# Sums of tokens on GpSimd in seven buffers, scores that wait piece by piece, and eight more raw slots

**Profiler page.** How to read it: one execution, slowest core, us unless ns; L and a number is a source line. 1 busy time by engine, 2 the same in 40 slices (tenths; PEclk the granted TensorE clock), 3 DMA queues, 4 the chain that set the end, 5 groups by cost and what they waited for, 6 DMA issues and landing times.

```text
span 964.5 us, 13212 instructions; the slowest of 8 cores (958.7 to 964.5 us)
## 1 busy us (share of the span) xinstructions
PE 938.2 (97%) x5297; PEld 902.9 (94%) x5297; DVE 607.7 (63%) x828; ACT 493.1 (51%) x687; POOL 29.2 (3%) x32
## 2 busy tenths in 40 slices
PE   8999599999999999999999999999999999999997
PEld 7999599999999999999999999999999998778785
DVE  5975476658653567676678455654332357887887
ACT  6745164456622536456364455444221335779875
POOL 0044100000000000000000000000000000000000
PEclk9999799999999999999999999999999999999999
DMA  9673333434532206456240455546442338429995
GB/s 285 210 217 141 131 118 122 131 110 117 146 88 66 66 2 196 131 172 199 68 130 2 132 148 142 146 134 199 126 131 88 109 120 297 159 88 274 322 324 213
DMA packets 39660, 144.74 MB, mean 150 GB/s; under 512 B 4912, under 2 KB 5296, under 8 KB 39088
## 3 DMA queue, kind: packets, MB, share of 16 engines
q1 hardware_dynamic: 37008, 134.97, 45.2%
q0 software_dynamic: 2304, 8.39, 2.5%
q10 hardware_dynamic: 288, 0.55, 0.3%
HBM read 139.17 MB, written 4.72 MB: 149 GB/s over the span
## 4 chain that ended last, share of the span: by engine, by line
PE 76%; DMA 9%; DVE 7%; ACT 4%; POOL 3%; issue 1%; SPq 0%; DVEq 0%; ACTq 0%; POOLq 0%
PE bank L841 21%; PE bank L843 20%; PE bank L842 20%; PE bank L1026 4%; PE bank L1024 4%; PE bank L1025 4%; DMA w_raw<-in_w_units 4%; DMA left<-in_x_units 2%; DMA x_rest_in<-in_x_rest 2%; DVE w_cut_lo L1594 1%; DMA left_sums<-left 1%; PE bank L1205 1%; ACT w_cut_late_hi L1299 1%; ACT w_cut_hi L1299 1%; DVE w_cut_late_lo L1594 1%
## 5 line engine op out<-in xcount | busy, mean ns | idle before, releaser
L1593 DVE TENSOR_TENSOR w_cut_lo<-w_raw,w_cut_hi 128x1024 fp32r<-128x1024 f32 x119 | 151.1, 1273 | 100.7 <-ACT w_cut_hi L1299 100.7
L1299 ACT ACTIVATE w_cut_hi<-w_raw 128x1024 fp32r<-128x1024 f32 x119 | 124.4, 1051 | 62.3 <-PE bank L843 33.9
L841 PE MATMUL bank<-h_win_hi,w_cut_hi 128*128 128x384 f32 x216 | 73.3, 339 | 0.0
L842 PE MATMUL bank<-h_win_lo,w_cut_hi 128*128 128x384 f32 x216 | 72.8, 337 | 0.0
L843 PE MATMUL bank<-h_win_hi,w_cut_lo 128*128 128x384 f32 x216 | 72.8, 337 | 0.0
L1025 PE MATMUL bank<-b_part_lo,w_cut_hi 128*128 128x384 f32 x184 | 62.1, 337 | 0.0
L1026 PE MATMUL bank<-b_part_hi,w_cut_lo 128*128 128x384 f32 x184 | 62.1, 337 | 0.0
L1024 PE MATMUL bank<-b_part_hi,w_cut_hi 128*128 128x384 f32 x184 | 62.1, 337 | 0.0
L841 PE MATMUL bank<-hT_hi,w_cut_hi 128*128 128x384 f32 x180 | 60.7, 337 | 0.4 <-DVE hT_lo L1594 0.4
L843 PE MATMUL bank<-hT_hi,w_cut_lo 128*128 128x384 f32 x180 | 60.5, 336 | 0.0
L842 PE MATMUL bank<-hT_lo,w_cut_hi 128*128 128x384 f32 x180 | 60.5, 336 | 0.0
(11 more groups left out here) (397 smaller groups left out, 2697.8 us busy)
## 6 DMA issues: line engine op xcount, KB each, us to landing
w_raw<-in_w_units SPq DMA_DIRECT2D x163, 512.0 KB, 4.3
w_late<-in_w_units SPq DMA_DIRECT2D x40, 512.0 KB, 10.1
w_raw<-left_sums SPq DMA_DIRECT2D x16, 512.0 KB, 4.0
w_raw<-in_x_units SPq DMA_DIRECT2D x12, 512.0 KB, 3.8
left<-in_x_units POOLq DMA_DIRECT2D x8, 512.0 KB, 7.6
left_sums<-left POOLq DMA_DIRECT2D x8, 512.0 KB, 3.5
x_rest_in<-in_x_rest SPq DMA_DIRECT2D x2, 1280.0 KB, 16.1
w_cut_in<-in_w_units SPq DMA_DIRECT2D x4, 512.0 KB, 5.0
```

The lines of the kernel that those rows point to most:

```text
L841: pe.matmul(dst, stat[0], mov[0], start=first, stop=False)
L842: pe.matmul(dst, stat[0], mov[1], start=False, stop=False)
L1299: act.activation(unit(u, slice(None))[0], raw(u), ACT.Copy, scale=1.0 if scale is None else scale) \
L1593: return dve.tensor_tensor(dst, src, hi.bitcast(f32), ALU.subtract)
```

**Starting point.**

- time, median of 3 runs: 967.51 us (966.53 to 967.78)
- the profiled execution's own time: 966.29 us
- its span, slowest core (5): 964.5 us
- spans of the cores: 958.7 to 964.5 us, mean granted clock 0.992 to 0.997
- TensorE busy: 938.2 us (97%)
- VectorE, ScalarE, GpSimd busy: 607.7, 493.1, 29.2 us
- SyncE waits for GpSimd's last store: 31.6 us, once
- ScalarE waits for GpSimd's last store: 9.9 us, once, up to 102.57 us of the span
- last of the three sums of x ends, GpSimd's first load is issued: 41.9 us, 42.5 us
- one sum of GpSimd, and from one to the next: about 2.4 us, 3.3 us
- shares of the chain of waits: TensorE 76%, DMA 9%, VectorE 7%, ScalarE 4%, GpSimd 3%

**Reference program.**

```python
def layer(x, layer):                       # two layers, x is 1024 tokens x 1024 wide, float32
    h = rms_norm(x, g_pre_mix[layer])
    if layer % 2 == 0:                     # 4 heads, q and k 256 wide, v 512 wide
        h = retention_mixer(h, w_in_ret, w_out_ret, log_decay_fwd, log_decay_bwd)
    else:                                  # 16 query heads, 4 key heads, 64 wide, |t-s| <= 128
        h = windowed_gqa_mixer(h, w_in_attn, w_out_attn, sink)
    x = x + rms_norm(h, g_post_mix[layer])
    h = squared_relu_mlp(rms_norm(x, g_pre_mlp[layer]), w_up[layer], w_down[layer])
    return x + rms_norm(h, g_post_mlp[layer])

# retention, what the chunked scans add up to, per head (forward s <= t, backward s > t):
#   o[t] = sum_s decay(t, s) * (q[t] . k[s]) * v[s];   out = (silu(g) * rms(o)) @ w_out
# attention: softmax over the band of 3 blocks of 128 with ALiBi and a sink column
# mlp: relu(h @ w_up) ** 2 @ w_down, hidden width 4096
```

**Patch.** GpSimd works with seven buffers (three over `y`, one extra, three over the upper part of an operand) that have a semaphore each for loads and for stores. Its first four loads are issued after the first of the three sums of x, the loads for the second half between the sums of the first half, and the second half no longer waits for all the stores of the first. The engines that waited for all eight stores on one semaphore wait for each buffer's. The scores of a head wait for the key piece that their block of columns lies in, at blocks 0, 3 and 5, instead of for all three pieces at block 0. Eight raw slots for the last stage are added over buffers that are free by then, each with the job after which it may be loaded, and the ring's order is set so that the new slots follow the first ten loads of the late stage.

```diff
--- before.py
+++ after.py
@@ -226,37 +226,43 @@
 DIRECT = [U["AO", b] for b in range(PLAIN_UNITS, KT)] + [U["UP1", 0, c] for c in range(DIRECT_UP)]
 
 
-def raw_slot(u):
-    if u in DIRECT:
-        return RAW + LATE_RAW + RAW + DIRECT.index(u)
-    return u % RAW if u < FIRST_LATE else RAW + ring_place(u) % (LATE_RAW + RAW)
...
+EXTRA_RAW = (("QT", 1), ("QT", 1), ("PT", 3, 2), ("PT", 3, 2), ("PV", 2), ("PV", 2), ("PV", 2), ("PV", 3))
+LATE_SLOTS = [RAW + i for i in range(LATE_RAW + RAW)]
+EXTRA_SLOTS = [LATE_SLOTS[-1] + 1 + i for i in range(len(EXTRA_RAW))]
+RING = [*LATE_SLOTS[1:6], *EXTRA_SLOTS[0:2], *LATE_SLOTS[6:8], *EXTRA_SLOTS[2:7], LATE_SLOTS[8], LATE_SLOTS[0],
+        EXTRA_SLOTS[7]]
+
+
+def raw_homes():
+
+    homes, turn = [], 0
+    first = LATE_SLOTS + LATE_SLOTS[:1]
+    for u in range(len(UNITS)):
+        if u < FIRST_LATE:
+            homes.append(u % RAW)
+        elif u in DIRECT:
+            homes.append(EXTRA_SLOTS[-1] + 1 + DIRECT.index(u))
+        else:
+            homes.append(first[turn] if turn < len(first) else RING[(turn - len(first)) % len(RING)])
+            turn += 1
+    return homes
+
+
+RAW_SLOT = raw_homes()
 
 
...
@@ -503,6 +509,7 @@
     sd = sb("sd", [P, KT], f32)
     factor = sb("factor", [P, KT], f32)
     table = sb("table", [P, 2], f32)
+    row_at = at[0]
     row = sb("row", [P, WIN], f32)
     acc = sb("acc", [P, WIN], f32)
     sq = sb("sq", [P, 2, WIN], f32)
@@ -538,8 +545,9 @@
                 for i in range(2)] for pr in range(PAIRS)]
     t_part = [sb(f"t_part{pr}", [P, 4, WIN], f32, extra0 if pr == 0 else arena + 4 * part_bytes) for pr in range(PAIRS)]
     gates = [gated, t_part[0], gated, sb("gated3", [P, 4, WIN], f32, mask0)]
-    left = [sb(f"left{i}", [P, UNIT], f32, (y_at, y_at + 4 * UNIT, y_at + 8 * UNIT, operand0 + 4 * KT * WIN, extra0)[i])
-            for i in range(5)]
+    left = {name: sb(f"left_{name}", [P, UNIT], f32, offset) for name, offset in
+            [(f"y{i}", y_at + 4 * i * UNIT) for i in range(3)] + [("extra", extra0)]
+            + [(f"a{i}", operand0 + 4 * KT * WIN + 4 * i * UNIT) for i in range(3)]}
     x_rest_in = sb("x_rest_in", [P, 2, KT, PIECE], f32, operand0)
 
 
@@ -577,6 +585,9 @@
     h1T = pair("h1T", [P, KT, P], operand0 + 8 * D)
     ff1T = pair("ff1T", [P, FB, P], attn0)
     ff_r = sb("ff_r", [P, 2, HALF], f32, y_at)
+    w_extra = [sb(f"w_extra{i}", [P, UNIT], f32, offset) for i, offset in enumerate(
+        [row_at, row_at + 4 * UNIT] + [operand0 + 4 * i * UNIT for i in (4, 5)] + [arena + 4 * i * UNIT for i in range(3)]
+        + [y_at + 4 * UNIT])]
     z_tok = sb("z_tok", [P, 2, HALF], f32, y_at + 8 * D)
     q_tok = [tmp[:, :, :].rearrange("p a t -> p (a t)")[:, half * HALF:(half + 1) * HALF] for half in range(2)]
     sums, total, sd_tok, inv_tok, sum_x, sd_x, inv_x = (tok[:, i:j] for i, j in ((0, 2), (2, 3), (3, 4), (4, 5), (5, 6),
...
@@ -603,7 +614,8 @@
     mask_half, mask_arg, mask_ready = sem("mask_half"), sem("mask_arg"), sem("mask_ready")
     q_ready, silu_ready = sem("q_ready"), sem("silu_ready")
     t_made, b_ready, ax_ready = sem("t_made"), sem("b_ready"), sem("ax_ready")
-    left_loaded, left_made, left_stored = sem("left_loaded"), sem("left_made"), sem("left_stored")
+    left_made = sem("left_made")
+    left_loaded, left_stored = ({name: sem(f"left_{what}_{name}") for name in left} for what in ("loaded", "stored"))
     sq_ready, sq_used = sem("sq_ready"), sem("sq_used")
     factor_ready = sem("factor_ready")
     xs_ready, xs_summed = sem("xs_ready"), sem("xs_summed")
@@ -670,7 +682,9 @@
         if u in DIRECT:
             kind, i, _, _ = SLOTS[CUT_SLOT[u]]
             return {"w_cut": w_cut_in, "behind": w_behind_in, "late": w_late_in}[kind][:, i, :]
-        slot = raw_slot(u)
+        slot = RAW_SLOT[u]
+        if slot in EXTRA_SLOTS:
+            return w_extra[EXTRA_SLOTS.index(slot)][:, :]
         if RAW <= slot < RAW + LATE_RAW:
             return w_late[:, slot - RAW, :]
         return w_raw[:, slot if slot < RAW else slot - RAW - LATE_RAW, :]
@@ -699,6 +713,11 @@
             eng.wait_ge(y_scaled, KT * (POST_ROWS.index(name) + 1))
         else:
             eng.wait_ge(evacuated[BANK[n]], EVACUATIONS[n])
+
+    def left_out(eng):
+
+        for name, count in (("y0", 1), ("y1", 2), ("extra", 1), ("a0", 1), ("a1", 1), ("a2", 2)):
+            eng.wait_ge(left_stored[name], 16 * count)
 
     def await_cut(eng, u):
 
@@ -764,6 +783,8 @@
                     sp.wait_ge(unit_read, READ_MIDWAY.index(before) + 1)
                 elif before is not None:
                     await_cut(sp, before)
+                elif RAW_SLOT[u] in EXTRA_SLOTS:
+                    job_ended(sp, JOB[EXTRA_RAW[EXTRA_SLOTS.index(RAW_SLOT[u])]])
                 elif u >= FIRST_LATE:
                     job_ended(sp, JOB["DOWN", KT - 1])
                 name = UNITS[u]
@@ -773,7 +794,7 @@
                     src = x_units[left_unit(LEFT[name[2]], name[3])]
                 else:
                     src = left_sums[LEFT_SUMS.index(name[2]), name[3]]
-                sp.dma_start(raw(u), src).then_inc(raw_loaded[raw_slot(u)], 16)
+                sp.dma_start(raw(u), src).then_inc(raw_loaded[RAW_SLOT[u]], 16)
 
             load(0)
             for i, (first, end) in enumerate(FIRST_LANES):
@@ -789,7 +810,7 @@
                 sp.dma_start(dst, src.partition_broadcast(P)).then_inc(params, 16)
             for u in range(4, len(UNITS)):
                 if UNITS[u] == ("X", 0, 1, 0):
-                    sp.wait_ge(left_stored, 16 * 8)
+                    left_out(sp)
                 if UNITS[u] == ("O", RH - 1, 1):
 
                     job_ended(sp, JOB["X", PAIRS - 1, STEPS - 1, 3])
@@ -814,26 +835,48 @@
             pool.memset(ones[:, :], 1.0).then_inc(consts, 1)
             pool.memset(eps_t[:, :], EPS).then_inc(consts, 1)
             pool.wait_ge(consts, CONSTS)
-            def store_left(t, count, buf, step):
-
-                pool.wait_ge(left_made, 4 * t + count)
-                pool.dma_start(left_sums[LEFT_SUMS.index(step), t], left[buf][:, :]).then_inc(left_stored, 16)
-
+            def load_left(name, block, t):
+
+                pool.dma_start(left[name][:, :], x_units[left_unit(block, t)]).then_inc(left_loaded[name], 16)
+
+            def await_left(name, count=1):
+
+                pool.wait_ge(left_loaded[name], 16 * count)
+
+            def combine_left(count, dst, in0, in1, op, step, t):
+
+                if count:
+                    pool.wait_ge(left_made, count)
+                pool.tensor_tensor(left[dst][:, :], left[in0][:, :], left[in1][:, :], op).then_inc(left_made, 1)
+                pool.wait_ge(left_made, count + 1)
+                pool.dma_start(left_sums[LEFT_SUMS.index(step), t], left[dst][:, :]).then_inc(left_stored[dst], 16)
+
+            pool.wait_ge(x_summed, 1)
+            for name, block in (("y0", (0, 0)), ("y1", (1, 0)), ("y2", (1, 1)), ("extra", (0, 1))):
+                load_left(name, block, 0)
+            await_left("y0")
+            await_left("y1")
+            combine_left(0, "a2", "y0", "y1", ALU.subtract, 4, 0)
             pool.wait_ge(x_summed, 3)
-            for t in range(2):
-                if t:
-                    pool.wait_ge(left_stored, 16 * 4)
-                for i, block in enumerate(((0, 0), (0, 1), (1, 0), (1, 1))):
-                    pool.dma_start(left[i][:, :], x_units[left_unit(block, t)]).then_inc(left_loaded, 16)
-                pool.wait_ge(left_loaded, 16 * 4 * (t + 1))
-                pool.tensor_tensor(left[4][:, :], left[0][:, :], left[2][:, :], ALU.subtract).then_inc(left_made, 1)
-                store_left(t, 1, 4, 4)
-                pool.tensor_tensor(left[2][:, :], left[2][:, :], left[3][:, :], ALU.add).then_inc(left_made, 1)
-                store_left(t, 2, 2, 3)
-                pool.tensor_tensor(left[0][:, :], left[2][:, :], left[0][:, :], ALU.subtract).then_inc(left_made, 1)
-                store_left(t, 3, 0, 1)
-                pool.tensor_tensor(left[1][:, :], left[1][:, :], left[0][:, :], ALU.subtract).then_inc(left_made, 1)
-                store_left(t, 4, 1, 5)
+            load_left("a0", (0, 0), 1)
+            load_left("a1", (1, 0), 1)
+            await_left("y2")
+            combine_left(1, "y1", "y1", "y2", ALU.add, 3, 0)
+            load_left("y2", (1, 1), 1)
+            combine_left(2, "y0", "y1", "y0", ALU.subtract, 1, 0)
+            await_left("extra")
+            combine_left(3, "extra", "extra", "y0", ALU.subtract, 5, 0)
+            pool.wait_ge(left_stored["y1"], 16)
+            load_left("y1", (0, 1), 1)
+            pool.wait_ge(left_stored["a2"], 16)
+            await_left("a0")
+            await_left("a1")
+            combine_left(4, "a2", "a0", "a1", ALU.subtract, 4, 1)
+            await_left("y2", 2)
+            combine_left(5, "a1", "a1", "y2", ALU.add, 3, 1)
+            combine_left(6, "a0", "a1", "a0", ALU.subtract, 1, 1)
```

(34 more changed lines are left out.)

**Effect.** The kernel now needs 0.65% more time.

With the change the kernel takes 973.66 us (median of 5 runs, 973.52 to 975.11) against 967.51 us of before (966.53 to 969.13): the ratio is 1.0065 with a 95% interval of 1.0036 to 1.0094, slower by 0.65%.

What follows compares the result with a forecast made beforehand. TensorE, busy 97% of the span, was taken to bound the kernel, so only its gaps and late thin stretches could shrink. 967.5 - 14 (gap, clock, kT_lo waits) - 4 (last stage) + 1 (VectorE) = 950.5; predicted 950 us, range 944 to 957.

Steps and rivals of the forecast that it cites:

- The gap at 95 us: TensorE's largest gap, ended by kT_lo: earlier GpSimd sums remove 10.8 us; with clock and other kT_lo waits, 14 us together.
- The allowance of 1 us for GpSimd meeting VectorE: GpSimd's denser sums meet VectorE's masks and key copies and may stretch them: 1 us taken off the gain.
- The last stage: From 900 to 957 us, a loss of some 5.6 us with DMA nearly full; eight more slots gain 4 us.
- the half clock behind a gap: Behind the 10.8 us gap the granted clock was 0.74 for 8 us: about 2 us more to gain.
- a way to end slower: Eight sums starve VectorE from 46 to 73 us, TensorE runs dry, last stage stays cut-bound: 970 us; slower given 0.03.

Runs made afterwards that it cites:

- the old ring: The change with GpSimd's first sum held until the first norm is through, and the ring of nine raw slots of before: 955.68 to 1067.28 us, no interval.
- the small standstill without sums: The change with the first sum held and three unused VectorE fills ahead of the first norm's factors: 959.25 us, ratio 0.9871; timed again, 959.88 to 1067.35 us.

**Why the prediction was wrong.**

**The outcome.** 950 us was forecast, with a range of 944 to 957 us, and 973.66 us measured: slower by 0.65%. The main cause of the measured outcome is TensorE's clock. In that timing 18 of 20 pairs of cores had a low mean clock (0.962 to 0.969), and their spans were 967.4 to 973.3 us; the profiled run shows where: from 66 to 68 us until 227 to 229 us all eight cores ran at 0.81 of full speed. The two pairs that were spared had 951.9 to 954.3 us in the same runs, with the same program. The stretch costs 16 to 18 us. Without it the change is some 10 us faster than before (956.6 to 958.2 us in a second timing, beside 968.0 and 968.4 us), with it 6 us slower. TensorE's busy time says the same: 954.9 us for 938.2, with equal instructions. What made the clock fall is shown only in part.

**The gap at 95 us** (10.8 us, GpSimd's sums late, ScalarE and then the scores behind them, and 2 us of half clock). Right: the last store is issued at 71.6 us for 99.2, and no wait for the keys' rests is left. Two steps of it were missed. 10.8 us was the worst core: over the eight cores the gap was 4.4 to 10.8 us, 6.8 in the mean. And the scores' waits by piece alone closed most of it, where the forecast put it down to GpSimd's earlier sums: with GpSimd's program put back, and its stores in the mean as late as ever, TensorE was idle there 0.2 to 5.1 us, 1.9 in the mean, and the kernel took 957.4 us for the 968.3 of before.

**The allowance of 1 us for GpSimd meeting VectorE.** This is the term that was mis-sized. On the worst core two operations of VectorE grew by 4.5 us together (0.49 to 2.62 us and 0.17 to 2.55 us), on the other seven one by some 2.1 us, ahead of the mask that the first norm's factors wait behind. TensorE stood 2.3 to 5.1 us there, for 0 to 2.0 us before, and seven of the eight cores then ran at half clock for 3.4 or 6.8 us. With the first sum held until the norm was through, and nothing else changed, the kernel took 953.0 us; at full clock the change took 956.6 to 958.2 us, on another occasion. So it is some 4 to 5 us, not 1. The row was at hand in the kernel before: the rest of a cut, 1.22 us by itself, that began while a sum of GpSimd ran,

```profile
87.22 2.71 DVE L1593 TENSOR_TENSOR w_cut_lo<-w_raw,w_cut_hi 128x1024 fp32r<-128x1024 f32 x1 [0.46 <-ACT w_cut_hi L1299]
```

and the short operations ahead of the mask stood in a chain for which TensorE already waited up to 2.0 us.

**The last stage** (4 us from eight more slots). Right in kind and too large: the chain over the last 96 us was a third DMA before,

```profile
by line: DMA w_raw<-in_w_units 35.5%; DVE w_cut_lo L1594 8.8%; DVE w_cut_late_lo L1594 6.2%; ACT w_cut_late_hi L1299 5.6%; ACT w_cut_hi L1299 5.5%; PE bank L841 3.9%; DVE w_cut_lo L1593 3.8%; ACT ff_r L1547 3.8%; DVE w_cut_behind_lo L1594 3
```

and over the last 94 us after it is TensorE's own:

```profile
by line: PE bank L886 30.5%; PE bank L885 30.2%; PE bank L884 30.2%; PE bank L1303 3.7%; DVE x_tok L1946 0.8%; ACT ff_r L1561 0.7%; DVEq L773 0.7%; DVE z_tok L1938 0.4%; issue 0.2%; DVE tok L1941 0.2%; DVE tok L1937 0.2%
```

but the slots had only 2.6 us to gain: the stage takes 102.4 us with them and 105.0 us with the old ring, mean of the eight cores. Together, with the first sum held so that nothing is lost to VectorE, the kernel took 953.0 us for the 968.3 of before, 15.3 us of the 18 that were forecast for the gap and the stage.

**The clock.** The sum had no term for it beyond the half clock behind a gap: that was the step that failed the sign, and 16 to 18 us stood in its place. The forecast named a way to end slower, VectorE starved by eight sums in a row, TensorE dry and the clock down behind each gap, 970 us, and gave it 0.03. VectorE held up and TensorE dry did come, once, for 2.3 to 5.1 us. But what cost the time was not half clock behind gaps, it was a third level that no row of before showed, and the last stage was not bound by the cuts: that 970 us lies near the measured 973.66 is luck.

**What brings the fall, as far as it is known.** In the two profiles that show it both cores of a pair fall at times that differ by at most 0.3 us (each counted from its core's own start) and stay down equally long (159.4 us in one pair, 162.1 in another), 3 to 9.5 us after the half clock behind the standstill has ended (one core of twelve had no half clock there). The low mean clock came in 18 of 20 pairs in the first timing of the change, where before took 969.1 us at most, and no later run of before with such a pair took under 973.4 us. In another timing it came in 9 of 16 with GpSimd's program put back and a standstill of 9 to 15.5 us made by idle work on VectorE, and beside that in 0 of 16 without the idle work and in 0 of 16 with the first sum held (standstills up to 2.1 us); with the change's standstill filled by matmuls whose results go unused it came in 1 of 14. That made any standstill look sufficient, and it is not: with 4 to 6 us of it and no sums of GpSimd during it, 0 of 14 and 1 of 12 pairs fell, with GpSimd's sums running through its end 3 of 14; the change itself, timed again, had it in 1 of 18; and a kernel with no standstill over 1.3 us in its profiled run had it in 4 of 16 on a chip where before had it in 6 of 26. So a long standstill with its restart is a way into it, shown on one occasion; that the change's own of 2.3 to 5.1 us is one is argued and not shown. The occasion weighs heavily too, and what decides is open: two timings recorded under the same chip number gave the kernel before 2 of 28 and 8 of 26.

Whether the two cores of a pair restarting together matters (in the kernel with the long standstill the fallen pairs restarted 0.6 and 0.9 us apart, the others 3.6 us) was not tried by itself; the small standstill without sums had pairs 0.6 to 0.9 us apart that did not fall.

The Trainium skill, "TensorE: Matmul & The Clock Gate", section "Seeing it yourself", tells of a peak-current limiter that takes a die to 13/16 of its clock when three or more of its cores run dense matmuls, and holds it there while the load lasts. The level agrees (0.81). Here it took pairs and not dies, it ended at about 228 us with TensorE as busy as it had been, and many runs with all eight cores at work never showed it (mean clock 0.993 to 0.999 on the eight cores in one of the change's own).

**What to carry to other kernels.**

Moving an off-path engine's work earlier is not free where its operations hold up those of an engine that is on the path (0.17 us became 2.55): hold it behind the last short operations of that engine which TensorE waits for (one wait more, 953.0 us). On a kernel where all cores run TensorE without a rest, a long new standstill can cost more than its length (9 of 16 pairs fell, at 16 to 18 us); read the granted clock of every core before the waits, and time a gain of one per cent on more than one chip or occasion before believing its sign.

**What the runs showed of the hardware.**

- A third level of TensorE's clock: 0.81 for about 160 us (67 to 228 us), in pairs of cores, both equally long, worth 16 to 18 us; a core at full clock ran 939 matmuls in that stretch where a slowed one ran 840.
- It depends on the occasion: the same program had it in 18 of 20 pairs and in 1 of 18 (by the mean clock of each core); the kernel before in none of its first timing (969.1 us at most), later in 2 of 28, 3 of 26, 6 of 26 and 8 of 26.
- A small scaling of 16 columns on VectorE took 2.55 us and not 0.17 when it met a sum of GpSimd, and GpSimd's sum 4.17 us and not 2.4 when it met VectorE's mask.
